# The decay of the decode states: from eight ScalarE instructions a tile to one GpSimd instruction

### What does this kernel compute?

```python
# for each decode sequence and head: one step of the scan
h_t = exp(dt_t * A) * h_{t-1} + dt_t * x_t B_t^T      # new state, an output
y_t = h_t C_t                                         # then + d_skip * x_t, gated by silu(z)
```

### What was edited?

GpSimd multiplies a whole tile of old state by its decay in one instruction, with the decay broadcast over the 128 columns. It does so ahead of its wait for the outer product, and waits for its own result before the addition. ScalarE no longer waits for the state's load and keeps the eight outer products.

```diff
@@ -293,6 +293,7 @@
         snew_ready = sem("snew_ready")
+        decayed = sem("decayed")
@@ -532,8 +533,14 @@
             def new_states(i):
 
+                at = state[:, i % STATES]
+                if i == 0:
+                    pool.wait_ge(htok_ready, 1)
+                pool.wait_ge(in_st[i % STATES], 16 * (i // STATES + 1))
+                g.tensor_tensor(at, at, chd[:, i, 8:16].unsqueeze(2).to_broadcast([P, NSM, P]), ALU.mult)\
+                    .then_inc(decayed, 1)
+                pool.wait_ge(decayed, i + 1)
                 pool.wait_ge(outer_ready, i + 1)
-                at = state[:, i % STATES]
                 g.tensor_tensor(at, at, outer[i % 3], ALU.add).then_inc(snew_ready, 1)
                 pool.wait_ge(snew_ready, i + 1)
@@ -756,10 +763,6 @@
                 if i == 0:
                     act.wait_ge(dtx_ready, 1)
-                act.wait_ge(in_st[i % STATES], 16 * (i // STATES + 1))
-                for b in range(NSM):
-                    at = state[:, i % STATES, b, :]
-                    a.activation(at, at, ACT.Copy, scale=chd[:, i, 8 + b:9 + b])
                 act.wait_ge(b_loaded[i // 2 % 2], 16 * (i // 4 + 1))
```

### Where does the old version spend its time?

The page is one execution under the profiler, slowest core; times in us unless marked ns, Lnnn a source line. Parts: engine busy times, 40 slices in busy tenths (PEclk is TensorE's granted clock), DMA queues, the critical chain, the costliest instruction groups (busy, mean ns, idle before and its releaser), DMA issues.

```text
span 580.3 us, 7618 instructions
## 1 busy us (share of the span) xinstructions
PE 537.1 (93%) x2749; PEld 348.8 (60%) x2749; DVE 264.4 (46%) x783; ACT 163.7 (28%) x386; POOL 85.2 (15%) x103
## 2 busy tenths in 40 slices
PE   5999999997997877999989899999999999999994
PEld 3788888885765655888755334343434343434882
DVE  0799798537556684102253032323232323223654
ACT  3211311116687873502242111111101010102533
POOL 4000063513435340030000000000000000000000
PEclk9999999999998897999999999999999999999999
DMA  8844443688868757794197996999999999999101
GB/s 336 277 146 147 145 145 146 160 250 265 234 210 282 253 191 289 281 384 159 63 394 300 422 424 267 401 423 422 420 422 422 420 422 423 420 420 422 44 0 75
DMA packets 35692, 164.27 MB, mean 283 GB/s; under 512 B 5768, under 2 KB 12744, under 8 KB 19664
## 3 DMA queue, kind: packets, MB, share of 16 engines
q1 hardware_dynamic: 25200, 140.27, 62.1%
q0 software_dynamic: 5920, 21.27, 10.6%
q10 hardware_dynamic: 4544, 2.37, 1.6%
HBM read 155.06 MB, written 8.84 MB: 282 GB/s over the span
## 4 chain that ended last, share of the span: by engine, by line
PE 86%; DVE 7%; ACT 4%; issue 2%; POOL 1%; DVEq 0%; POOLq 0%; ACTq 0%
PE ps L974 22%; PE ps L1226 19%; PE ps L1073 10%; PE ps L1256 10%; PE ps L1201 5%; PE ps L1289 5%; DVE xraw_s L1508 2%; PE ps L1159 1%; PE ps L1128 1%; PE ps L965 1%; PE ps L1153 1%; PE ps L941 1%; PE ps L1166 1%; PE ps L923 1%; PE ps L1000 1%
## 5 line engine op out<-in xcount | busy, mean ns | idle before, releaser
L974 PE MATMUL ps<-u,ring 128*128 128x264 f32 x640 | 145.6, 390 | 0.0
L974 PEld LDWEIGHTS ps<-u,ring 128*128 128x128 f32 x640 | 123.2, 193 | 21.9 <-issue 0.8
L1226 PE MATMUL ps<-ring,xraw 128*64 128x512 f32 x464 | 102.8, 595 | 5.0 <-DVE glu L1720 4.9
L1226 PEld LDWEIGHTS ps<-ring,xraw 128*64 128x64 f32 x464 | 33.0, 137 | 63.5 <-issue 62.8
L1073 PE MATMUL ps<-cat,ring 128*128 128x264 f32 x256 | 59.1, 394 | 1.6 <-DVE cat L1558 1.6
L1256 PE MATMUL ps<-ring,xraw 128*64 128x512 f32 x256 | 58.5, 599 | 0.7 <-ACT xraw L886 0.7
L1073 PEld LDWEIGHTS ps<-cat,ring 128*128 128x128 f32 x256 | 49.7, 195 | 11.2 <-issue 2.7
L636 POOL DMA_INDIRECT xbc<-u_rows,slot_tok x8 | 7.6, 949 | 256.4 <-DVE slot_tok L1675 256.4
L1256 PEld LDWEIGHTS ps<-ring,xraw 128*64 128x64 f32 x256 | 17.0, 137 | 32.1 <-issue 28.7
L562 POOL TENSOR_TENSOR glu<-asg 128x256 f32<-128x256 f32 x8 | 21.4, 2669 | 96.2 <-ACT asg L708 96.2
L1720 DVE COPY glu<-ps 128x264 f32<-128x264 f32 x8 | 3.5, 433 | 68.2 <-PE ps L1266 68.2
(11 more groups left out here) (301 smaller groups left out, 623.0 us busy)
## 6 DMA issues: line engine op xcount, KB each, us to landing
ring<-in_w_moe SPq DMA_DIRECT2D x90, 1024.0 KB, 13.7
ring<-in_w_in SPq DMA_DIRECT2D x20, 1024.0 KB, 5.3
ring<-in_w_out SPq DMA_DIRECT2D x8, 1024.0 KB, 6.5
ring<-in_state_s POOLq DMA_DIRECT2D x8, 512.0 KB, 9.1
out_h_s_out<-ring POOLq DMA_DIRECT2D x8, 512.0 KB, 5.7
ring<-in_w_pleg SPq DMA_DIRECT2D x4, 1024.0 KB, 22.2
glu<-bc_rows POOLq DMA_DIRECT2D x4, 512.0 KB, 6.3
ring<-bc_rows POOLq DMA_DIRECT2D x4, 512.0 KB, 7.4
```

What stands on the lines that cost most here:

```text
L974: ins = mm(ps[:, BANK[n], 0:T], wv[:, k, q * P:(q + 1) * P], u[:, k, :], start=(k == 0), stop=(k == KD - 1))
L1226: ins = mm(ps[e * CAP:(e + 1) * CAP, gu, :], xg[:, 4 * hf + k, e * CAP:(e + 1) * CAP], wk, start=(hf == 0 and k == 0), stop=(hf == 1 and k ...
```

### How fast was the old version?

| | us |
|---|---|
| time, median of 3 (577.41 to 577.8) | 577.48 |
| the profiled execution: its own time | 582.06 |
| its span | 580.3 |
| TensorE (PE) busy | 537.1 (93%) |
| VectorE (DVE) busy | 264.4 (46%) |
| ScalarE (ACT) busy | 163.7 (28%) |
| GpSimd (POOL) busy | 85.2 (15%) |

### What happened to the run time?

Change in run time: +2.6%.

The changed kernel takes 595.48 us (median of 5, 591.57 to 596.29); the kernel before, beside it, 577.8 us (median of 5, 577.41 to 582.62). The ratio estimated from all these executions is 1.0262, with a 95% interval of 1.0222 to 1.0301; the quotient of the two medians is 1.031, with the executions before in two groups (577.41 to 577.8, and 579.8 and 582.62). On another occasion the same two kernels gave 593.92 us (median of 4, 590.89 to 594.87) and 581.29 us (median of 13, 577.5 to 583.12), ratio 1.0229 (1.0182 to 1.0276). By these ratios the change makes the kernel 2.3 to 2.6% slower. The profiled execution of the changed kernel took 591.57 us, with a span of 589.8 us; that of before took 582.06 us with a span of 580.3 us, so the two traces hold 9.5 us of the difference.

The account below looks back on a forecast made before the run. TensorE bounds most of the kernel, but from item 3 on it waits for VectorE. Some 8 us of delays less 2 to 4 at the end start the output projection 4 to 5 us later: 582.0 us, range 576.5 to 586.5.

Parts of the forecast that it names:

- its sum over the items: Items 3 to 6: delays of about 2.2, 2.3, 1.2 and 2.3 us, some 8 us in all.
- VectorE's chain, not ScalarE's, sets the pace of the scan's items: Until the last gate VectorE's chain sets the end; 2.4 us a tile off ScalarE gains nothing except up to 4.7 at gates.
- GpSimd has the time for it: GpSimd's added multiplication of about 2.0 to 2.4 us a tile looks affordable, but GpSimd and VectorE exclude each other.
- The earlier additions fall into VectorE's products: Outer products end 2.4 us earlier, at about 169.0, inside VectorE's products of tile 0, holding item 3 up by about 2.2 us.
- 1.2 and 2.3 us more at items 5 and 6, some 8 in all: Further delays at items 5 and 6 from GpSimd holding VectorE, after 2.2 us at item 3 and 2.3 at item 4.
- VectorE operations with two operands in SBUF are held: They wait until GpSimd's instruction ends: one product took 2.44 us beside an addition where its neighbours took 0.28.
- The end gives back 2 to 4 us: At the shorter end ScalarE's time is saved, though tile 7's multiplication also collides, leaving 2 to 4 us back.
- The rest shifts unchanged: From the output projection, starting 4 to 5 us later, all behind it is TensorE's chain and shifts.

### Why the prediction had the direction right and the size wrong

The forecast was 582.0 us, in a range of 576.5 to 586.5; the kernel took 595.48 us. The scan's items are the eight groups of matmuls (0 to 7) between which the eight tiles of decode states are worked on; TensorE waits for VectorE's operands before items 3 to 7.

The main cause: while GpSimd runs an instruction that reads two tensors in SBUF, VectorE's instructions behind it that read only SBUF stand still until its end, and the change both adds eight GpSimd instructions of 1.91 us and moves the additions of 2.35 us to times at which others wait for VectorE. In the traces such instructions of VectorE took 16.0 us longer than the same ones elsewhere (held time), against 4.3 us before the change (+11.7), in the stretch that ends with the output projection, and the projection started 10.7 us later. A GpSimd multiplication of nearly the same size (1.81 us) that nobody reads, put in the same place in the old kernel, made that stretch 9.9 us longer and the kernel 2.4% slower (593.35 against 579.5 us).

The step of the prediction that failed is its sum over the items. It had the new multiplications collide at tile 7 only, and left TensorE's clock out, so that it put the output projection 4 to 5 us later; it came 10.7 us later.

Point by point:

- *VectorE's chain, not ScalarE's, sets the pace of the scan's items.* Right. Every late item in the new trace waited for VectorE. With the decay left out and the additions kept at their old times ScalarE's saving appeared mainly at the end: items 3 to 7 came at most 0.8 us earlier, the output projection 3.9 us (0.5 of it from fewer holds).
- *GpSimd has the time for it.* Right, and of no help. With the decay left out it was idle for 2.7 to 4.8 us before its additions of tiles 2 to 4, and that kernel was still 1.5% slower than before.
- *The earlier additions fall into VectorE's products.* Right, to the place: the addition of tile 2 was expected at 169.0 us of the trace and came at 168.93, and item 3 was forecast to be late by 2.2 us and was by 2.2. Item 4 was forecast at 2.3 us more and measured 2.0.
- *1.2 and 2.3 us more at items 5 and 6, some 8 in all.* Here the sum failed. They were 3.3 and 3.5 us, 11.9 in all by item 7. The forecast put the holds by the new multiplications at nothing everywhere but at tile 7. The one of tile 5 held a copy of 4 columns for 2.20 us just before item 5, behind an addition that had held the last instruction of the products for 1.95 us. At item 6 the hold itself was as forecast, 2.12 us for 2.3; the other 1.4 us are TensorE's clock, below. A hold shifts VectorE against GpSimd, so the next collision can't be read off the old trace: with the spare multiplication in the old kernel, one operation of 1.81 us added 4.0 us to the delay of item 4.
- *VectorE operations with two operands in SBUF are held.* Right, but too narrow as the list of what is held. The copy of 4 columns reads one tensor, and beside an addition four `tensor_scalar` differences, one tensor each, took 2.97 us instead of 0.87 in the kernel with the spare multiplication. With two GpSimd fills of 0.92 us in place of the multiplication, the two-input products ran on at 0.29 us, but four single-input `tensor_scalar` differences took 1.63 us instead of 0.87. Beside a GpSimd operation that reads, both kinds are held. What reads PSUM (the copies and sums that take the scan's results) took its usual time beside GpSimd too (0.42 us for a copy of 256 columns, in all 20 cases of the eight traces).
- *TensorE's clock* was not in the sum. VectorE's holds lengthened TensorE's idle time, 6.75 us before item 5 against 1.83, and it came back at a lower granted clock: 0.50 of full speed, the 1.2 GHz level, from 194 to 198 us, where item 5 had 1.00 before. Item 5's first matmuls took 0.70 us instead of 0.45. From its first matmul to VectorE's start on the result item 5 took 3.19 us (1.78 before) and item 6 3.19 us (2.31 before); item 4, which had 0.57 before and 1.00 now, got 1.2 us quicker. Net +1.1 us.
- *The end gives back 2 to 4 us.* Too much. From item 7 to the projection the new trace is only 1.2 us shorter, although 0.9 us more is held there, so about 2.1 us are left for ScalarE's saving. So 11.7 of holds, 1.1 of clock and -2.1 for ScalarE (what is left over, not measured by itself) make the 10.7 us, where 4 to 5 were forecast; the forecast's own terms, 8 less 2 to 4, give 4 to 6.
- *The rest shifts unchanged.* In the traces yes (-1.2 us). But the forecast was added to 577.5 us, while the traced execution of before took 582.06, and with 10.7 in place of 4 to 5 it would still have been only 588.2 us. The medians lie 12.6 to 17.7 us apart, more than the 9.5 us of the traced executions. Where the clock was recorded, the executions of before took 577.4 to 578.0 us at a mean granted TensorE clock of 0.992 to 0.995 and 579.5 to 583.1 at 0.978 to 0.989; the changed kernel took 590.9 to 591.6 at 0.984 and 593.4 to 596.3 at 0.970 to 0.978. Two executions of before at 0.983 took 582.19 and 579.5 us, 8.7 to 12.1 us less than the changed kernel at 0.984, which is about what the traces say. The trace of before is of one of its longer executions (582.06 us at 0.986), that of the changed kernel of its shortest (591.57 us), so the two traces show less than the medians. In both the clock is below full speed almost only between 150 and 240 us and in the last part (from 550 us on): 0.96 and 0.89 from 150 to 195 and from 195 to 240 us before, 0.92 and 0.89 after. Across the executions the longer time goes with the lower clock. Whether the clock is its cause, and where the longest executions of the changed kernel lose their time, stays open, since no trace was taken of one of them.

The Trainium skill, "SBUF — State Buffer", section "Who interferes with whom", states this rule: a VectorE instruction with two SBUF inputs contends with a GpSimd instruction that reads SBUF and not with one that only writes, copies and `tensor_scalar` in their 2-port modes contend with either, and the second to issue is fully blocked for the whole instruction of the first. These traces agree: 0.29 us for two-input products beside a fill, 2.45 us beside an addition; differences of 0.87 us stretched to 1.63 beside fills; and GpSimd's addition itself took 2.49 us instead of 2.35 when a VectorE product was running beside its start. By the same section a VectorE instruction with at most one SBUF input, outside those modes, doesn't contend, and the readers of PSUM kept their time. No run shows which mode an instruction was in. And who issued second can't be told from the records here: some VectorE instructions that were held have the earlier start (last section).

### What carries over to other kernels?

Before work is moved to an idle GpSimd, look at what VectorE does at the times at which it would run: if VectorE's chain is the one others wait for, each GpSimd operation that reads tensors can cost up to its full length there (1.9 to 2.4 us here), even when the VectorE instruction that it meets takes 0.16 us by itself. Relieving an engine that nobody waited for can do harm by itself when its results trigger GpSimd earlier: with the decay left out altogether, so that ScalarE did less and GpSimd no more, the kernel was 1.5% slower than before. Price such a change by replaying the two engines' timelines against each other from the first shifted instruction, and widen the range, because every hold moves the following collisions. Add TensorE's clock: a matmul group behind a longer wait can run at half of it, as item 5's did behind 6.75 us.

### What did the runs show of the hardware that was not expected?

- GpSimd fills of 968 columns (0.92 us each) held VectorE's single-input SBUF operations (four of 128 columns, 1.63 instead of 0.87 us) and left its two-input products alone (0.29 us).
- A held instruction's own size doesn't matter: a copy of 4 columns took 2.36 us instead of 0.16, an operation on 8 columns 2.18 instead of 0.23.
- The order of the records doesn't tell who holds whom. In the changed kernel the copy's record begins at 190.84 us, 0.42 us ahead of the multiplication (191.26) that it had to sit out; with the additions held back the products at 174.35 and 184.06 began 0.5 and 0.75 us ahead of theirs (174.86 and 184.81), and with the spare multiplication one began 0.37 us ahead (174.44 and 174.81). In all four GpSimd came straight from issuing a transfer. The issue by itself held nothing there: products beside one kept 0.28 us (173.71 to 174.14 us, with the additions held back). Why the earlier record lost was not tried and stays open.
- A GpSimd multiplication of 1024 columns with one operand broadcast along the columns took 1.91 us, with both full the addition took 2.35 us.
- Executions of the kernel before differed by up to 5.7 us (577.38 to 583.12), with a mean granted clock between 0.978 and 0.995.
